# Merge gates, output gates and full-attention projections of the second block in wide matmuls, with their halves added on VectorE

### What does this kernel compute?

```python
z = split_columns(hn @ w_in[l] + b_in[l])
...
y_a = rglru_branch(...) * jax.nn.silu(z['lru_gate'])
y_b = nsa_branch(...) * jax.nn.silu(z['nsa_gate'])
y_c = fox_branch(rms_norm(split_heads(z['fox_q'], FOX_HEADS), fox_q_gain[l]),
                 rms_norm(split_heads(z['fox_k'], FOX_HEADS), fox_k_gain[l]),
                 split_heads(z['fox_v'], FOX_HEADS), log_f) * jax.nn.silu(z['fox_gate'])
mg = jax.nn.sigmoid(z['merge']).reshape(b, s, N_BRANCH, D_MODEL)
merged = (mg[:, :, 0] * (y_a @ w_branch[l, 0])
          + mg[:, :, 1] * (y_b @ w_branch[l, 1])
          + mg[:, :, 2] * (y_c @ w_branch[l, 2]))
h = h + merged @ w_out[l]
```

### What does the change do?

```diff
--- before.py
+++ after.py
@@ -321,7 +321,7 @@
         p_ok, p_land, h_ok = sem("p_ok"), sem("p_land"), sem("h_ok")
         e_sq, e_st, e_in = sem("squares"), sem("e_stored"), sem("e_loaded")
         SH0, _p = {}, 0
-        for name, n in (("fi", 44), ("pg", 16)):
+        for name, n in (("fi", 44), ("bra", 16), ("ng", 8), ("fx", 24), ("brb", 16), ("fg", 8), ("brc", 16), ("pg", 16)):
             SH0[name] = _p
             _p += n
         NMOD1 = 8
@@ -345,14 +345,14 @@
 
         GS = [[3 + 2 * u, 4 + 2 * u] if u < 5 else [8 + u] for u in range(8)]
 
-        SUMS = ("qkv", "dt", "sp0", "sp1", "wo", "fi", "fo", "w2", "pg")
+        SUMS = ("qkv", "dt", "sp0", "sp1", "wo", "fi", "fo", "ng", "fx", "fg", "w2", "pg")
         LEADS = ("lx", "fi")
         FREED, WIDE, REGION, SHARED, _n = [], [], [], [], {True: 0, False: 0}
         for name, _, r in PHASES:
             for i in range(r):
                 lead, t = name in LEADS and i < 4, i - 4 if name in LEADS and 4 <= i < 7 else None
                 triple = t is not None
-                by_dve = lead or name in SUMS or name[:2] == "br" and i % 4 >= 2
+                by_dve = lead or name in SUMS or name[:2] == "br"
                 _n[by_dve] += 1
                 e = len(FREED)
                 if lead or name in ("sp0", "sp1") and i == 2:
@@ -362,7 +362,7 @@
                 else:
                     REGION.append((e % 2, 0))
                 SHARED.append(1 if t == 1 else 0)
-                WIDE.append(name in SUMS and not triple and not lead)
+                WIDE.append(name[:2] == "br" and i % 4 < 2 or name in SUMS and not triple and not lead)
                 FREED.append((by_dve, _n[by_dve]))
 
         QBANKS = (pw[:, 1, :], pw[:, 2, :], accp[:, 0, :], accp[:, 1, :], pw[:, 3, :], pw[:, 4, :])
@@ -1058,7 +1058,7 @@
                 if 2 <= c < 18 and c % 2 == 0:
                     head_sum(6 + c // 2)
                 if c >= 18 and c % 2 == 0:
-                    pe.wait_ge(*out_of(E0["fx"] + c))
+                    pe.wait_ge(shaped, SH0["fx"] + c)
                     transposes([fx[:, c - 2, :], fx[:, c - 1, :]], c // 2 - 1)
             attention(NSA_B, len(BATCH), "b")
             for n in range(16, 24):
@@ -1424,24 +1424,12 @@
                 split_hi(C0["br" + ph] + n + 1)
                 if n % 3 < 2:
                     m = n // 3 * 2 + n % 3
-                    if m >= 4:
-                        act.wait_ge(*out_of(E0["br" + ph] + (m - 4) // 2 * 4 + 2 + m % 2 + 1))
-                    elif m == 0 and ph == "a":
-                        act.wait_ge(acts_ok, 7)
-                    elif m == 0:
-                        act.wait_ge(yb_ok, 8 if ph == "b" else 16)
-                    take(C0["br" + ph] + n, E0["br" + ph] + n // 3 * 4 + n % 3, tm2[:, m % 4, :], ACT.Sigmoid,
-                         bias=C("b2", B2["mg" + ph] + m))
+                    shape(E0["br" + ph] + n // 3 * 4 + n % 3, tm2[:, m % 4, :], ACT.Sigmoid, bias=C("b2", B2["mg" + ph] + m))
 
             def gate_take(ph, t):
 
                 split_hi(C0[ph] + t + 1)
-                done = 8 if ph == "fg" else 0
-                if t == 0:
-                    act.wait_ge(*out_of(E0["brb" if ph == "fg" else "bra"] + 32))
-                if t >= 4:
-                    act.wait_ge(yb_ok, done + t - 3)
-                take(C0[ph] + t, E0[ph] + t, tm2[:, t % 4, :], ACT.Silu, bias=C("b2", B2[ph] + t))
+                shape(E0[ph] + t, tm2[:, t % 4, :], ACT.Silu, bias=C("b2", B2[ph] + t))
 
             act.wait_ge(pad_ok, 1)
             act.dma_start(wabs[:, :, :, :], wab[:, 0:4]).then_inc(wab_in, 16)
@@ -1562,30 +1550,30 @@
                     act.wait_ge(spx, 2)
                     act.activation(sft[32:40, 1, :], sft[32:40, 0, :], ACT.Exp, scale=-1.0).then_inc(spe, 1)
             split_hi(C0["fx"] + 1)
-            act.wait_ge(yb_ok, 8)
             for c in range(25):
                 if 0 < c < 24:
                     split_hi(C0["fx"] + c + 1)
                 if 3 <= c < 19 and c % 2:
                     head_root(7 + (c - 3) // 2, hr_[:, :], hv_[:, :], he_[:, :], 512)
                 if 2 <= c < 18 and c % 2 == 0:
-                    act.wait_ge(*out_of(E0["fx"] + c))
+                    act.wait_ge(shaped, SH0["fx"] + c)
                     head_squares(6 + c // 2, two(fx, c - 2))
                 if c >= 19 and c % 2:
                     copy_out(8 + (c - 19) // 2, vn3[:, :, c - 19:c - 17, :])
                 if c < 24:
-                    take(C0["fx"] + c, E0["fx"] + c, fx[:, c, :], ACT.Identity, bias=C("b2", B2["fx"] + c))
+                    shape(E0["fx"] + c, fx[:, c, :], ACT.Identity, bias=C("b2", B2["fx"] + c))
             copy_out(11, vn3[:, :, 6:8, :])
             attention(NSA_B, len(BATCH), "b")
             for n in range(16, 24):
                 branch_take("b", n)
             for t in range(8):
                 gate_take("fg", t)
-            act.wait_ge(yb_ok, 16)
             act.wait_ge(x1f_st, 256)
-            act.dma_start(x2T[:, :, :].rearrange("p k n -> p (k n)"), x1f_d).then_inc(x2_in, 16)
             for n in range(24):
                 branch_take("c", n)
+                if n == 0:
+                    act.wait_ge(yb_ok, 16)
+                    act.dma_start(x2T[:, :, :].rearrange("p k n -> p (k n)"), x1f_d).then_inc(x2_in, 16)
             act.wait_ge(acts_ok, 8)
             act.dma_start(eT[:, :, :].rearrange("p k n -> p (k n)"), e_d).then_inc(e_in, 16)
             for j in range(16):
@@ -2280,12 +2268,14 @@
             def branch_post(ph, n):
 
                 split_lo(C0["br" + ph] + n + 1)
+                if n % 3 < 2:
+                    add(C0["br" + ph] + n, E0["br" + ph] + n // 3 * 4 + n % 3, tm2[:, (n // 3 * 2 + n % 3) % 4, :])
                 if n % 3 == 2:
                     for h in range(2):
                         m = n // 3 * 2 + h
                         e = E0["br" + ph] + n // 3 * 4 + 2 + h
                         o = accM[:, m, :] if ph == "a" else t3[:, h, :]
-                        dve.wait_ge(*out_of(e - 1))
+                        dve.wait_ge(shaped, SH0["br" + ph] + m + 1)
                         dve.wait_ge(used, 2 * (C0["br" + ph] + n) + h + 1)
                         dve.tensor_tensor(o, acc_of(e), tm2[:, m % 4, :], ALU.mult).then_inc(summed, 1)
                         if ph != "a":
@@ -2400,7 +2390,12 @@
 
             def gated(ph, src, t):
 
-                dve.wait_ge(*out_of(E0[ph] + t + 1))
+                if t < 8:
+                    add(C0[ph] + t, E0[ph] + t, tm2[:, t % 4, :])
+                t -= 1
+                if t < 0:
+                    return
+                dve.wait_ge(shaped, SH0[ph] + t + 1)
                 dve.drain()
                 dve.tensor_tensor(src[:, t, :], src[:, t, :], tm2[:, t % 4, :], ALU.mult)
                 dve.drain()
@@ -2439,6 +2434,9 @@
                     dve.drain().then_inc(zf_ok, 1)
             for c in range(24):
                 split_lo(C0["fx"] + c + 1)
+                if c == 0:
+                    gated("ng", nk, 8)
+                add(C0["fx"] + c, E0["fx"] + c, fx[:, c, :])
                 if c == 3:
                     dve.wait_ge(gn_mm, 2)
                     dve.tensor_copy(cn[:, :, :], pw[:, 4, 0:S].rearrange("p (t n) -> p t n", t=2)[:, :, 32:40]).then_inc(gn_ok, 1)
@@ -2453,6 +2451,8 @@
                 gated("fg", fx, t)
             for n in range(24):
                 branch_post("c", n)
+                if n == 0:
+                    gated("fg", fx, 8)
                 if n == 2:
                     dve.wait_ge(x2_in, 16)
                 if n % 3 == 2:
```

### What did one profiled run look like?

One profiled execution on the slowest core, in us unless ns is written; L12 is line 12 of the kernel. 1 busy time (PEld: TensorE's weight loads), 2 busy tenths in 40 slices (PEclk: granted clock), 3 DMA queues, 4 the chain that ended last, 5 costly groups with the idle time before them and its releaser, 6 DMA issues.

```text
span 3326.2 us, 53885 instructions
## 1 busy us (share of the span) xinstructions
PE 3227.2 (97%) x22929; PEld 2988.1 (90%) x22929; DVE 2254.3 (68%) x2733; ACT 1547.1 (47%) x1603; POOL 0.2 (0%) x4
## 2 busy tenths in 40 slices
PE   6999999999999999999999999999999999999999
PEld 4888999989999799988888888889899999999987
DVE  5787567778777878777776565776555654555676
ACT  2333666634555344433333333466656474443333
POOL 0000000000000000000000000000000000000000
PEclk9999999999999999999999999999999999999999
DMA  9887554556454776566665566545533444455554
GB/s 376 337 313 257 187 182 181 179 235 253 178 180 177 301 261 247 189 248 232 228 230 202 183 204 202 185 165 177 207 129 139 164 168 149 152 179 209 208 184 158
DMA packets 110419, 693.12 MB, mean 208 GB/s; under 512 B 11519, under 2 KB 18751, under 8 KB 36324
## 3 DMA queue, kind: packets, MB, share of 16 engines
q1 hardware_dynamic: 97776, 655.30, 54.0%
q10 hardware_dynamic: 12404, 34.38, 2.8%
HBM read 679.05 MB, written 13.72 MB: 208 GB/s over the span
## 4 chain that ended last, share of the span: by engine, by line
PE 86%; DVE 6%; DMA 3%; ACT 2%; DVEq 1%; issue 1%; ACTq 0%; SPq 0%
PE accp L507 22%; PE accp L512 14%; PE accp L514 14%; PE accp L513 14%; PE accp L508 12%; DVE wlo L1611 2%; DMA raw<-w 2%; PE accp L510 1%; ACT whi L1087 1%; PE pw L588 1%; DVE macc L1674 1%; PE pw L993 1%; PE pw L1028 1%; PE pw L578 1%; DVE macp L1674 1%
## 5 line engine op out<-in xcount | busy, mean ns | idle before, releaser
L1611 DVE TENSOR_TENSOR wlo<-raw,whi 128x2048 fp32r<-128x2048 f32 (+1 forms) x544 | 1201.8, 2210 | 553.8 <-ACT whi L1087 548.4
L1087 ACT ACTIVATE whi<-raw 128x2048 fp32r<-128x2048 f32 (+1 forms) x544 | 1002.9, 1847 | 612.5 <-DMA raw<-w 579.9
L512 PE MATMUL accp<-act,whi 128*128 128x256 f32 x3680 | 1063.3, 289 | 14.3 <-ACT gl L1097 5.4
L514 PE MATMUL accp<-act,wlo 128*128 128x256 f32 x3680 | 1044.0, 284 | 0.0
L513 PE MATMUL accp<-act,whi 128*128 128x256 f32 x3680 | 1043.9, 284 | 0.0
L512 PEld LDWEIGHTS accp<-act,whi 128*128 128x128 f32 x3680 | 708.8, 193 | 24.7 <-issue 9.5
L513 PEld LDWEIGHTS accp<-act,whi 128*128 128x128 f32 x3680 | 708.9, 193 | 5.4 <-issue 5.0
L514 PEld LDWEIGHTS accp<-act,wlo 128*128 128x128 f32 x3680 | 708.5, 193 | 0.0
L507 PE MATMUL accp<-act,whi 128*128 128x512 f32 x1830 | 650.8, 398 | 1.5 <-DVE tf L1621 0.9
L508 PE MATMUL accp<-act,wlo 128*128 128x256 f32 x1952 | 527.8, 281 | 0.0
L507 PEld LDWEIGHTS accp<-act,whi 128*128 128x128 f32 x1830 | 343.7, 188 | 80.7 <-DVE tf L2138 1.2
(11 more groups left out here) (503 smaller groups left out, 4165.1 us busy)
## 6 DMA issues: line engine op xcount, KB each, us to landing
raw<-w SPq DMA_DIRECT2D x480, 1024.0 KB, 4.8
raw<-w SPq DMA_DIRECT2D x64, 704.0 KB, 4.1
mraw_a<-wm SPq DMA_DIRECT2D x38, 1024.0 KB, 8.3
mraw_b<-wm SPq DMA_DIRECT2D x24, 1024.0 KB, 8.9
mraw_c<-wm SPq DMA_DIRECT2D x16, 1024.0 KB, 6.9
mraw_x<-wm SPq DMA_DIRECT2D x10, 1024.0 KB, 14.8
acb<-ac_d ACTq DMA_DIRECT2D x8, 1024.0 KB, 4.7
mraw_w<-wm SPq DMA_DIRECT2D x8, 1024.0 KB, 7.0
```

The costliest lines, as they stand in the source:

```text
L512: pe.matmul(acc[:, 0:S], wh, x2[:, 0, :], start=first, stop=False)
L514: mm = pe.matmul(acc[:, 0:S], wl, x2[:, 0, :], start=False, stop=last)
L1087: act.activation(whi[:, c % 4, 0:k, :], raw[:, c % 4, 0:k, :], ACT.Copy).then_inc(hi_done, 1)
L1611: dve.tensor_tensor(wlo[:, c % 4, 0:k, :], raw[:, c % 4, 0:k, :], whi[:, c % 4, 0:k, :].bitcast(F32), ALU.subtract).then_inc(lo_done, 1)
```

### How long did it take before?

| | before |
|---|---|
| time, median of 3 runs | 3328.04 us (3322.73 to 3331.66) |
| the profiled execution's own time | 3328.01 us |
| its span | 3326.2 us |
| granted TensorE clock, mean | 0.992 |
| TensorE matmuls (PE) busy | 3227.2 us, 97% |
| VectorE (DVE) busy | 2254.3 us, 68% |
| ScalarE (ACT) busy | 1547.1 us, 47% |
| DMA | 208 GB/s mean |
| chain that ended last | PE 86%, DVE 6%, DMA 3%, ACT 2% |

### What was expected?

The prediction took TensorE, busy 97% of the span, to set the pace where the change acts. It summed 3328.0 - 9.5 (wide chunks) + 2 (exposed places) = 3320.5 us, and predicted 3320 us, between 3312 and 3328.

### Did it help?

New time over old: 1.0028, so close to no change.

The changed kernel takes 3336.94 us (median of 8 runs, 3332.67 to 3340.36) against 3326.11 us for the kernel before (8 runs, 3322.73 to 3331.66). The ratio is 1.0028, with a 95% interval of 1.0019 to 1.0038: by the ratio it is slower by about 9 us (the medians lie 10.8 us apart), and the forecast was 6 to 8 us faster.

What follows compares the result with a forecast made beforehand.

Steps and rivals of the forecast that it cites:

- A wide chunk gains about 0.11 us: On TensorE, a 512-column matmul streams the same columns as two 256-column ones; chunks end 5.65 us apart instead of 5.76.
- 88 x 0.11 = 9.5 us: Gates in three branches, output gates and projections, 88 chunks made wide, together take 9.5 us off TensorE's path.
- Nearly all of the new VectorE work stays hidden: VectorE's 88 sums of 0.69 us, 61 us, hide behind next chunks of over 5 us; VectorE is about half busy.
- Exposed places: Last value transposes and a phase's last attention product, where TensorE has no chunk left: about 0.8 us each, 2 us together.
- Moving the load of x2T and running the output gates a chunk later: Two side edits of the change, the x2T load and the output gates' timing, claimed not to matter; no cost counted.
- The strongest way to end slower: Attention's in-order queues: 16 steps each pass sum and function to TensorE, 18.6 us back, 3337 us; chance of slower 0.08.

### Why was the prediction wrong?

The main cause is program order, not work. Each of the 88 results now passes through VectorE's sum before ScalarE's function, and in VectorE's order the sums stood behind the preparation of later weights and other long work, while ScalarE rounded the next weights only after the function. With the sums moved ahead of that work, and every instruction kept, the kernel took 3317.8 us, 0.9966 of the kernel before, where the change as made had 1.0028. In the profiled executions the changed phases took 7.8 us more than before; by an estimate from the traces about 3 us of that is TensorE's clock, which was lower for longer, and the rest is waiting.

- **A wide chunk gains about 0.11 us, TensorE's columns being the same.** Right. With the sums first, two gates and a branch chunk took 17.04 us instead of 17.28, 0.12 us for each wide chunk.
- **88 x 0.11 = 9.5 us come off TensorE's path.** The size was right (the product is 9.7, which changes nothing), but only where TensorE still set the pace. In the branch phases behind the sparse attention two wide gates won 0.2 us and the chunk behind them lost 0.2.
- **Nearly all of the new VectorE work stays hidden, since each result has over 5 us of the next chunk to hide behind and low parts are made two chunks ahead.** This is the step that failed. It compared one sum of 0.69 us with a chunk, and VectorE's busy share with 100%. What had to fit into a chunk was a chain: sum 0.69, function 0.51, rounding 1.90, low part 2.29 us, 5.4 us in all, against 5.65 us of a wide chunk. Anything else in the same queues breaks it. The product of a branch chunk made it too long by 0.2 us; inverse roots and head scaling made two projections 12.98 us instead of 12.37; and a softplus of 9 us ahead of one gate's sum stopped TensorE for 6.4 us, where it had waited 2.0 us before. With only the 8 output gates around that softplus narrow again, the kernel took 3329.1 us, 0.9998 of the kernel before (of the 10.6 us that the changed phases fell by, about half is the clock, by the same estimate); with only the 24 projections narrow again 3332.2 us, 1.0008.
- **Exposed places (the last value transposes, the last attention product of a phase) cost 2 us.** Right for the waits. The one before the last value transposes grew from 0.6 to 2.0 us, the one before the last product of the full attention from 0.7 to 1.4 us, 2.1 us together; the one before the last sparse product stayed at 0.7 us. The two lines are the last product before and after:

```profile
2904.39 1.16 PE L1028 MATMUL pw<-pT,vn 128*128 128x128 f32 x8 [0.69 <-ACT pT L1554]
2912.71 1.16 PE L1028 MATMUL pw<-pT,vn 128*128 128x128 f32 x8 [1.37 <-ACT pT L1542]
```

  Not counted was the clock: the start of the full attention, behind those transposes, took 13.5 us instead of 11.8 at a mean granted clock of 0.70 instead of 0.81.
- **Moving the load of x2T and running the output gates a chunk later should not matter.** No run tested either alone. With both kept and only the sums moved ahead, every group of two gates and a branch chunk in the third branch took 17.04 or 17.05 us (17.28 before), so neither cost anything there. What did cost among the output gates was the place of a sum: that of the fourth gate, on which TensorE's bank depends, stood behind the softplus.
- **The strongest way to end slower is the attention, 0.69 and 0.47 us at each of 16 steps, 3337 us.** The number agrees with the measured 3336.9 us by luck. The phase with the 12 sparse steps became 2.8 us faster. The 4 full-attention steps did lose, 1.9 us (108.6 to 110.4), with waits of TensorE for a branch product that grew from 1.0 to 2.7 us; with the sums moved ahead these waits were gone and the steps took 105.6 us. Most of the rest was lost outside the attention, 3.7 us around the gate of the sparse attention and 3.5 us in the projections.

The trace of the kernel before and the diff held all of it but the clock: the durations of rounding and low part, the order of both queues, and the softplus ahead of the next gate's instruction on VectorE. Following one result through both queues until the same point of the next chunk would have given 5.4 us before anything else.

The Trainium skill ("TensorE: Matmul & The Clock Gate", section "Step-by-step: what each phase is for") says that TensorE is the only engine that reorders instructions, and there only weight loads. The traces agree for VectorE: a sum whose matmuls had ended at 2608 us ran at 2619.5, behind the softplus. The Trainium skill also warns ("Perfetto Trace Analysis", section "Identifying the Most-Contended Engine") that matmul busy time is a poor measure of distance to the roofline. The traces agree: it read 97% before, after, and with the sums first, at 3326, 3334 and 3315 us of span.

### What carries over to other kernels?

When a step moves from one engine to two, write down the cycle that it closes: every instruction of both queues from this result's step to the next one's, with its measured time, and compare the sum with the period of the engine that sets the pace. Put what frees a buffer for that engine, here the sums, ahead of work that has a chunk or two of slack, here the low weight parts; the same instructions in another order were worth 0.6% here. A busy share of 70% on an in-order engine says little about whether a new instruction runs in time.

### What did the runs show of the hardware?

At the start of the full attention, where TensorE pauses several times, the granted clock differs from kernel to kernel. The windows of that stretch before, after, and with the sums first (window and its length, busy time of PE, PEld, DVE, ACT and POOL, granted clock, DMA share, GB/s):

```profile
2784.93:2796.74 11.81, 7.78 (x36) 6.82 (x37) 3.05 (x6) 4.05 (x10) 0.00 (x0) 0.81 0.27 89
```

```profile
2789.71:2803.20 13.49, 9.47 (x36) 7.95 (x37) 3.05 (x6) 4.05 (x10) 0.00 (x0) 0.70 0.15 64
```

```profile
2782.13:2792.30 10.17, 6.15 (x36) 5.18 (x37) 4.64 (x7) 2.42 (x8) 0.00 (x0) 1.00 0.23 97
```

The same 36 matmuls take 7.78, 9.47 and 6.15 us of TensorE at a mean granted clock of 0.81, 0.70 and 1.00 of the full 2.4 GHz, so the clock stood at the lower level of 1.2 GHz for over a third, over half and none of the stretch. TensorE waited 0.6, 2.0 and 1.3 us just ahead of the stretch, in that order, so the length of that one wait does not order the clocks. What does was not tried. This stretch alone lost 1.7 us against before in one kernel and gave back 1.6 in the other, beyond the waits that the change itself makes.

Behind the 6.4 us wait for the fourth gate's sum the clock was at the lower level for the first 4.0 us of matmuls: a 512-column and a 256-column matmul together stepped by 0.64 us instead of 0.35. The kernel before and the one with these gates narrow again both waited 2.0 us at this point; in the first the clock was at the lower level for 3.4 us of matmuls behind it, in the second not at all. So one profiled execution can differ from another by some 2 us at a place where both wait alike.
